# One activation table set, ten row gathers issued together, and attention scores copied out of PSUM with their maximum

### Which function is being tuned?

```
h = rms(x) * (1 + scale1) + shift1
p = h @ w_in                       # columns for three groups of heads
q, k = rms(q), rms(k); latent tokens: axial rotary, and 128 cached keys more
o_attn = softmax(q k^T / 8) v      # 8 query heads on 2 key heads
o_h = gated linear recurrence, both directions, then rms and gate
o_ft = 2-D DFT over positions and channels, then a linear map
x = x + gate1 * (concat(o_attn, o_h, o_ft) @ w_out)
h2 = rms(x) * (1 + scale2) + shift2
router: best group of 4, best 2 of its 4 experts, two weights per token
x = x + gate2 * sum over the two experts of weight * mlp_e(h2)
```

### Which lines change?

It has three parts.

1. ACT loads the table set `natural_log_exp_and_others` once at the start, a set for Silu once before the expert tiles of each layer, and the first set again after the last expert tile's DMA is issued. No other loads are left.
2. In attention DVE's instruction on each head's scores writes them, negated, from PSUM to `scr`, and their minimum (the negated maximum) to `st`. ACT's Exp reads them there with scale -1 and works in place. PE's next scores wait for `sc_max`. There are three pairs of buffers `PBUF` in place of two. The wait for a buffer to be transposed moves from ACT's Exp to that DVE instruction.
3. In the combine `y1` and `y2` have a buffer for each of the five tiles (`y1` over `pT`, where the expert tiles' buffers were). POOL issues all ten gathers at once; ACT weighs ahead (three tiles before the first output in the last layer); DVE makes the sum of tile t + 1 before the update with tile t.

Cut to its core, in the order of the file: the buffers, POOL (L498, L540), ACT (L587 and after), DVE (L997, L1281) and PE (L1440).

```diff
-PBUF = ((4, 5), (8, 9))
+PBUF = ((4, 5), (8, 9), (2, 3))
...
-        y1 = scr_flat[:, 2048:4096].rearrange("p (b d) -> p b d", b=2)
-        y2 = scr_flat[:, 4096:6144].rearrange("p (b d) -> p b d", b=2)
+        y1 = pT_flat[:, 0:TT * D].rearrange("p (t d) -> p t d", t=TT)
+        y2 = scr_flat[:, 0:TT * D].rearrange("p (t d) -> p t d", t=TT)
...
@@ -498,6 +500,8 @@
                             pool.wait_ge(qk_ok, 5 * (l + 1))
+                            pool.wait_ge(pt_ps, 2 * (l * NPAIR + 17) + 2)
+                            pool.wait_ge(pc_ps, samples(l, 17))
...
@@ -540,14 +544,9 @@
                 for t in range(TT):
-                    n = l * TT + t
-                    if n >= 2:
-                        pool.wait_ge(y_sum, n - 1)
                     for c, dst in enumerate((y1, y2)):
-                        if t >= 2 and c == 1:
-                            pool.wait_ge(yt_ps, n - 1)
-                        pool.indirect_dma_start(dst[:, t % 2, :], None, y_dram,
+                        pool.indirect_dma_start(dst[:, t, :], None, y_dram,
...
@@ -587,6 +586,7 @@
+            nc.scalar.preload_act_table_set(EXP_LN)
             act.wait_ge(par_sb, 1)
...
                             act.wait_ge(sc_max, 2 * n + b + 1)
-                            if i >= 2:
-                                act.wait_ge(pt_ps, 2 * (n - 2) + b + 1)
-                                if (i - 2) % TT != 0:
-                                    act.wait_ge(pc_ps, samples(l, i - 2))
-                            A_(scr[:, PBUF[i % 2][b], 0:w], ps[:, 1024 * b:1024 * b + w], ACT.Exp, bias=st[:, i % 3, 4 * b:4 * b + 1],
+                            probs = scr[:, PBUF[i % 3][b], 0:w]
+                            A_(probs, probs, ACT.Exp, scale=-1.0, bias=st[:, i % 3, 4 * b:4 * b + 1],
                                accum_out=st[:, i % 3, 4 * b + 1:4 * b + 2]).then_inc(sc_exp, 1)
...
+                nc.scalar.preload_act_table(ACT.Silu)
...
+                nc.scalar.preload_act_table_set(EXP_LN)
...
-                    weigh(0)
+                    for t in range(3):
+                        weigh(t)
                     for t in range(TT):
-                        if t + 1 < TT:
-                            weigh(t + 1)
+                        if t + 3 < TT:
+                            weigh(t + 3)
                         output(t)
...
@@ -997,9 +999,13 @@
                             if i >= 3:
-                                dve.wait_ge(sc_norm, 2 * (n - 3) + b + 1)
-                            V.tensor_reduce(st[:, i % 3, 4 * b:4 * b + 1], ps[:, 1024 * b:1024 * b + w], AX_X, ALU.max,
-                                            negate=True).then_inc(sc_max, 1)
+                                dve.wait_ge(pt_ps, 2 * (n - 3) + b + 1)
+                                if (i - 3) % TT != 0:
+                                    dve.wait_ge(pc_ps, samples(l, i - 3))
+                            V.tensor_tensor_reduce(out=scr[:, PBUF[i % 3][b], 0:w], in0=ps[:, 1024 * b:1024 * b + w],
+                                                   in1=tri[:, 0:1].to_broadcast([P, w]), op0=ALU.add, op1=ALU.min,
+                                                   scale=-1.0, scalar=BIG,
+                                                   accum_out=st[:, i % 3, 4 * b:4 * b + 1]).then_inc(sc_max, 1)
...
@@ -1281,11 +1288,16 @@
+                def total(t):
+                    dve.wait_ge(y_w, l * TT + t + 1)
+                    V.scalar_tensor_tensor(y2[:, t, :], y2[:, t, :], wgt[:, t, 1:2], y1[:, t, :], ALU.mult, ALU.add).then_inc(y_sum, 1)
+
+                total(0)
                 for t in range(TT):
...
-                    dve.wait_ge(y_w, n + 1)
-                    V.scalar_tensor_tensor(y2[:, j, :], y2[:, j, :], wgt[:, t, 1:2], y1[:, j, :], ALU.mult, ALU.add).then_inc(y_sum, 1)
+                    if t + 1 < TT:
+                        total(t + 1)
...
@@ -1440,7 +1452,7 @@
                         if i >= 1:
-                            pe.wait_ge(sc_exp, 2 * n)
+                            pe.wait_ge(sc_max, 2 * n)
```

More of the change, by code:

```diff
@@ L96 @@
 HEAD_TILE = {(h, t): 4 * h + t if t < 4 else 8 + h for h in range(2) for t in range(TT)}
+EXP_LN = "natural_log_exp_and_others"
 CONSTS = ("ident", "ones", "restart", "lvl", "blockones", "rot", "cosT", "sinT", "tri", "dft64", "tileno",
@@ L324, in build_program @@
         dn_sb = sem("dn_sb"); y_out = [sem(f"y_out{i}") for i in range(2)]
-        y_in = [sem(f"y_in{i}") for i in range(2)]; y_w = sem("y_w"); y_sum = sem("y_sum"); yt_ps = sem("yt_ps"); x_new = sem("x_new")
+        y_in = [sem(f"y_in{i}") for i in range(TT)]; y_w = sem("y_w"); y_sum = sem("y_sum"); yt_ps = sem("yt_ps"); x_new = sem("x_new")
         fin_ps = sem("fin_ps"); fin_sb = sem("fin_sb"); fin_out = sem("fin_out")
@@ L542, in _ @@
                 for t in range(TT):
-                    n = l * TT + t
-                    if n >= 2:
-                        pool.wait_ge(y_sum, n - 1)
                     for c, dst in enumerate((y1, y2)):
-                        if t >= 2 and c == 1:
-                            pool.wait_ge(yt_ps, n - 1)
-                        pool.indirect_dma_start(dst[:, t % 2, :], None, y_dram,
-                                                bass.IndirectOffsetOnAxis(ap=slot_i[:, t, c:c + 1], axis=0)).then_inc(y_in[t % 2], 16)
+                        pool.indirect_dma_start(dst[:, t, :], None, y_dram,
+                                                bass.IndirectOffsetOnAxis(ap=slot_i[:, t, c:c + 1], axis=0)).then_inc(y_in[t], 16)
         @block.scalar
@@ L819, in _ @@
                 act.dma_start(y_dram[(MT - 1) * P:MT * P, :], yb[:, j, :]).then_inc(y_out[j], 16)
+                nc.scalar.preload_act_table_set(EXP_LN)
                 def weigh(t):
-                    act.wait_ge(y_in[t % 2], 32 * nth(l, TT, t))
-                    A_(y1[:, t % 2, :], y1[:, t % 2, :], ACT.Copy, scale=wgt[:, t, 0:1]).then_inc(y_w, 1)
+                    act.wait_ge(y_in[t], 32 * (l + 1))
+                    A_(y1[:, t, :], y1[:, t, :], ACT.Copy, scale=wgt[:, t, 0:1]).then_inc(y_w, 1)
                 def output(t):
@@ L1231, in _ @@
                     if l > 0 and c == 0:
-                        all_of(dve, y_in, l - 1, TT, 32)
+                        for t in range(TT):
+                            dve.wait_ge(y_in[t], 32 * l)
                     seq(V.tensor_copy(slot_i[:, :, c], R(380 + 5 * c, 5)))
@@ L1462, in _ @@
                                 pe.wait_ge(pt_act if b == 0 else pt_dve, n)
-                            probs = scr[:, PBUF[j % 2][b], :]
+                            probs = scr[:, PBUF[j % 3][b], :]
                             for s in range(1 if j % TT == 0 else 4):
@@ L1470, in _ @@
                             for b in range(2):
-                                last = nc.tensor.transpose(bank(6, P, b * P), scr[:, PBUF[j % 2][b], NS:], ident[:])
+                                last = nc.tensor.transpose(bank(6, P, b * P), scr[:, PBUF[j % 3][b], NS:], ident[:])
                             last.then_inc(pc_ps, 1)
@@ L1721, in _ @@
                         last = nc.tensor.transpose(ps[:, 1024 * (t % 2) + k * P:1024 * (t % 2) + (k + 1) * P],
-                                                   y2[:, t % 2, k * P:(k + 1) * P], ident[:])
+                                                   y2[:, t, k * P:(k + 1) * P], ident[:])
                     last.then_inc(yt_ps, 1)
```

1 line of the change is left out of this document (removed).

### What did one profiled run look like?

How to read it: one execution, slowest core, us unless ns; L and a number is a source line. 1 busy time by engine, 2 the same in 40 slices (tenths; PEclk the granted TensorE clock), 3 DMA queues, 4 the chain that set the end, 5 groups by cost and what they waited for, 6 DMA issues and landing times.

```text
span 1919.6 us, 25027 instructions
## 1 busy us (share of the span) xinstructions
PE 1644.2 (86%) x10386; PEld 1182.7 (62%) x10386; DVE 683.1 (36%) x1202; ACT 432.2 (23%) x750; POOL 315.2 (16%) x303
## 2 busy tenths in 40 slices
PE   6999977877998999999659898778779859999993
PEld 3556655656555688888435555556555458888873
DVE  1283255665013222211146722557631231222123
ACT  3232345222013100000043233542210310000002
POOL 4000167331000100000010001763200000000001
PEclk9999999887998899999869899999879969999995
DMA  8912100431024899999922121003400058999965
GB/s 249 310 44 66 45 26 1 133 100 35 23 66 148 298 346 363 370 369 350 309 66 44 44 66 47 1 23 112 111 1 0 0 219 308 363 364 365 371 254 167
DMA packets 143496, 315.69 MB, mean 164 GB/s; under 512 B 25024, under 2 KB 99192, under 8 KB 130456
## 3 DMA queue, kind: packets, MB, share of 16 engines
q1 hardware_dynamic: 120240, 241.88, 37.3%
q0 software_dynamic: 11104, 37.26, 5.4%
q10 hardware_dynamic: 12040, 34.95, 4.6%
HBM read 279.46 MB, written 34.60 MB: 164 GB/s over the span
## 4 chain that ended last, share of the span: by engine, by line
PE 76%; DVE 12%; ACT 5%; issue 3%; DMA 3%; ACTq 0%; POOL 0%; DVEq 0%
PE ps L1311 19%; PE ps L1698 19%; PE ps L1712 9%; PE ps L1350 4%; ACT scr L565 4%; PE ps L1547 3%; PE ps L1427 3%; PE ps L1682 2%; PE ps L1450 2%; PE ps L1465 2%; DVE scr L936 2%; PE ps L1340 2%; PE ps L1607 1%; PE ps L1721 1%; PE ps L1357 1%
## 5 line engine op out<-in xcount | busy, mean ns | idle before, releaser
L1698 PEld LDWEIGHTS ps<-hT,ring 128*128 128x128 f32 x3200 | 369.2, 194 | 26.4 <-issue 22.0
L1698 PE MATMUL ps<-hT,ring 128*128 128x128 f32 x3200 | 370.0, 277 | 3.4 <-ACT hT L565 3.4
L1311 PE MATMUL ps<-hT,ring 128*128 128x512 f32 x960 | 270.4, 443 | 20.9 <-DVE pT L982 12.6
L1311 PEld LDWEIGHTS ps<-hT,ring 128*128 128x128 f32 x960 | 150.3, 196 | 143.4 <-issue 130.2
L565 ACT ACTIVATE pT<-ps 128x256 f32<-128x256 f32 (+3 forms) x74 | 33.5, 458 | 675.0 <-PE ps L1698 491.3
L1712 PE MATMUL ps<-ring,pT 128*128 128x512 f32 x400 | 179.6, 592 | 0.0
L532 POOL DMA_INDIRECT pT<-h_rows,slot_tok x50 | 47.1, 943 | 788.5 <-PE ps L1682 427.0
L493 POOL TENSOR_SCALAR scr<-scr,st 128x640 f32<-128x640 f32 (+1 forms) x80 | 129.1, 1626 | 70.2 <-DVE st L991 70.2
L1311 PE MATMUL ps<-pT,ring 128*128 128x512 f32 (+1 forms) x512 | 139.0, 434 | 1.7 <-ACT pT L565 1.7
L1273 DVE TENSOR_TENSOR pT<-ps,pT 128x256 f32<-128x256 f32 x50 | 21.2, 425 | 327.5 <-ACT pT L565 327.5
L1712 PEld LDWEIGHTS ps<-ring,pT 128*128 128x128 f32 x400 | 72.3, 190 | 72.7 <-issue 72.7
(11 more groups left out here) (214 smaller groups left out, 2000.8 us busy)
## 6 DMA issues: line engine op xcount, KB each, us to landing
ring<-in_w_gate_dram SPq DMA_DIRECT2D x50, 1024.0 KB, 7.5
ring<-in_w_up_dram SPq DMA_DIRECT2D x50, 1024.0 KB, 7.8
ring<-in_w_down_dram SPq DMA_DIRECT2D x50, 1024.0 KB, 7.0
ring<-in_w_ada_dram SPq DMA_DIRECT2D x48, 1024.0 KB, 5.5
y_rows<-pT ACTq DMA_DIRECT2D x50, 512.0 KB, 7.9
ring<-in_w_in_dram SPq DMA_DIRECT2D x14, 1024.0 KB, 7.4
h_rows<-scr ACTq DMA_DIRECT2D x10, 512.0 KB, 2.6
ring<-in_w_in_dram SPq DMA_DIRECT2D x16, 256.0 KB, 4.6
```

The source lines that it names most:

```text
L1311: ins = mm(out[:, a:b], lhs, rhs[:, a:b], start=start, stop=stop, **kw)
L1698: last = mm(bank(2 + j, P, at + c * P), w[:, k, c * P:(c + 1) * P], xk[:, j, k, :], start=(k == 0), stop=(k == KC - 1))
```

### How fast was the old version?

| | |
|---|---|
| median of 3 runs | 1917.9 us (1912.36 to 1919.61) |
| profiled execution, its own time | 1921.38 us |
| its span | 1919.6 us |
| PE busy | 1644.2 us, 86% of the span |
| DVE busy | 683.1 us, 36% |
| ACT busy | 432.2 us, 23% |
| POOL busy | 315.2 us, 16% |
| chain that ended last, by engine | PE 76%, DVE 12%, ACT 5%, issue 3%, DMA 3% |

### What did the forecast say?

Bound by attention's loop over PE, DVE and ACT, a combine chain without overlap, and exposed table loads. Loads 9.1, combines 8.5 and 13.5, attention 24 sum to 55.1 us off the median 1917.9: 1863 us, range 1850 to 1883.

### Did it help?

The edit saved 3.1% of the run time.

| | before | changed |
|---|---|---|
| median, us (4 runs each) | 1918.76 (1912.36 to 1920.57) | 1861.11 (1850.54 to 1862.07) |
| ratio, 95% interval | | 0.9691 (0.9668 to 0.9715) |
| measured again (9 and 5 runs) | 1919.83 (1912.32 to 1924.99) | 1853.48 (1852.57 to 1861.88) |
| ratio there | | 0.9670 (0.9648 to 0.9692) |
| profiled execution's own time, and span | 1921.38, 1919.6 | 1862.07, 1860.3 |

The kernel became 3.1% faster, 57.7 us by the medians; the prediction was 1863.0. The profiled execution of either kernel is among the slowest of these runs.

A forecast was written before the change was run, and what follows sets the result against it.

The forecast's parts named there:

- Attention: Attention, both layers: waiting for both Exps leaves the scores loop, POOL becomes the bound; 12.0 us per layer, 24 in all.
- I keep one gap as there is now: Attention: of POOL's idle 16.0 us per layer, 4.0 stay (2.6 in groups, the rest while the pipeline fills), leaving 12.0.
- The price of the copy: Attention: DVE's copy of a head's scores with their minimum takes 1.0 us, a pair 2.0 instead of 1.55.
- Combine 0: Combine of layer 0: DVE's sums and updates become the limit, 3.37 us per tile, ending at 976.1 instead of 984.65; 8.5 us.
- Combine, last: Combine of the last layer: pairs of rows come 3.52 us apart, end at 1902.9 instead of 1916.41; 13.5 us.
- Then PE is the limit: Last combine: after the first update, PE's output tiles (1.69 us) and transposes (1.98) in turn set the pace to 1898.4.
- the bound for that case: Last combine: the gain would be 14.7 us if DVE alone were the limit.
- Table loads: Heads and norms: seven of the 50 loads that disappear are on the chain, 1.30 us each; 9.1 us.
- the copy at half rate: Rival, attention: DVE's copy takes 1.49 us, attention gains nothing, 1887 us in all; chance 0.10.
- gathers that do not stay in flight: Rival, combines: ten gathers are held or arrive over 5.4 us per pair, 22 us lost, 1885 us; chance 0.06.
- DVE as the bound: Rival, attention: a far slower copy makes DVE the bound and the kernel slower, from 1.95 us per head; chance 0.04.

The follow-up runs named there:

- the two runs in which the old code took 86.5 and 86.7 us: Kernel before with the hand-placed table loads only, 1909.0 us (0.9944), and kernel before with the new combine only, 1897.7 us (0.9867).
- the tables alone: Kernel before with only the three table loads placed by hand; 1909.0 us, 0.9944 of the kernel before.
- the run with the copy twice: Changed kernel with a second, unused instruction of the copy's shape per head from the third pair on; 1894.6 us, 0.9891 of the kernel before.

### Why was the prediction right?

That the total came so close is in part luck. Between the two traces attention and the combines gave 7.7 us more than predicted, and the other stretches and the start 3.5 less; and the changed kernel's own median was 1861.1 at first and 1853.5 when measured again.

**Attention** was the largest term, and its mechanism held: the Exps leave the loop of scores, POOL becomes the bound, "with PE right behind". Its size was low by 2.6 us in layer 0 and 3.0 in layer 1. The step is "I keep one gap as there is now, 0.68, in each group (2.6 in 3.8 groups) and two more while the pipeline fills, 4.0 in all". The gaps between the wide normalisings are 0.70 + 0.80 + 0.80 = 2.30, 1.7 less, and none is added while the pipeline fills; the first wide one starts 1.53 behind the narrow one instead of 2.34, 0.8 less: 12.0 + 1.7 + 0.8 = 14.5, and 14.6 was measured. Part of the idle time that went was there because of PE's clock, which the prediction did not ask about. The first fifth of attention 0 before and after (the clock is the third number from the end):

```profile
245.18:262.15 16.97, 9.32 (x48) 5.42 (x50) 7.43 (x19) 6.90 (x20) 9.83 (x7) 0.80 0.22 70
```
```profile
247.07:261.12 14.05, 10.00 (x78) 6.54 (x80) 9.60 (x34) 8.71 (x23) 10.52 (x8) 1.00 0.27 84
```

The granted clock is 0.80 before and 1.00 after, and 0.61 in the two runs in which the old code took 86.5 and 86.7 us; in the rest of the stage it is 1.00 in all of them. In that first group POOL's gaps before the change, 2.34, 0.56, 2.28 and 0.68, are 1.7 more than in a later one (2.56, 0.23, 0.68 and 0.68). So, as an estimate, 1.7 of the 14.6 us go with the clock. At one clock, 1.00, a group gains 3.38 (20.28 less 16.90). What holds the clock up in the new code was not tested.

The price of the copy, 1.0 us, was also too high (0.75 per head), which cost nothing, since the loop stayed hidden. Whether it stays hidden is where the risk lay: with 1.5 us per head it does not, and that was shown.

**Combine 0**: 8.5 predicted, 9.1 in the one execution and 8.5 in the other. DVE without a gap was right; a tile takes 3.27 us instead of 3.37.

**Combine, last**: 13.5 predicted, 15.0 and 14.5 measured. The step that did not hold is "Then PE is the limit, with three output tiles at 1.69 and three tiles of transposes at 1.98". The rows show PE's work falling from 1.97 to 1.04 within the stage, and DVE as the limit to the end; the bound for that case was 14.7. Rows also come faster than 3.52 us apart, by ACT's weighings:

```profile
1835.12 1.15 ACT L564 ACTIVATE pT<-pT,wgt 128x1024 f32<-128x1024 f32 x1 [7.85 <-DMA scr<-y_rows,slot_i]
1838.53 1.15 ACT L564 ACTIVATE pT<-pT,wgt 128x1024 f32<-128x1024 f32 x1 [2.27 <-DMA scr<-y_rows,slot_i]
1841.19 1.15 ACT L564 ACTIVATE pT<-pT,wgt 128x1024 f32<-128x1024 f32 x1 [1.51 <-DMA scr<-y_rows,slot_i]
```

They start 3.41 and 2.66 us apart. The fall from 1.97 to 1.04 is PE's clock: it is granted at 0.50 up to 1845.0 us, at 0.75 on the mean from there to 1850.0 and at 1.00 behind that, while in the combine of layer 0 it stays at 0.50 from 945.8 to 961.1. Why it rises in the one and not in the other was not tested.

**Table loads**: 9.1 predicted, 9.8 as the difference of means over all runs, 10.8 (6 to 15) by the run with the tables alone. Each single load behaves as the row said, 1.28 and no more. Where one execution shows less, the clock of PE is the cause, as in the first head's norm of layer 0, before and after:

```profile
396.41 1.35 PE L1311 MATMUL ps<-scr,c_blockones 128*128 128x512 f32 x4 [0.80 <-ACT scr L565]
...
397.80 0.80 ACT L565 ACTIVATE scr<-ps,eps_t 128x640 f32<-128x640 f32 x1
398.61 1.28 ACT L565 ACT_TABLE_LOAD   x1
399.90 0.74 ACT L565 ACTIVATE scr<-scr 128x640 f32<-128x640 f32 x1
```
```profile
383.51 2.50 PE L1323 MATMUL ps<-scr,c_blockones 128*128 128x512 f32 x4 [0.80 <-ACT scr L564]
...
386.04 0.79 ACT L564 ACTIVATE scr<-ps,eps_t 128x640 f32<-128x640 f32 x1 [2.59 <-PE ps L1323]
386.87 0.74 ACT L564 ACTIVATE scr<-scr 128x640 f32<-128x640 f32 x1
```

The load between Ln and Exp is gone, but the sums of squares ahead of them take 2.50 us on PE instead of 1.35, and of the load's 1.28 us only 0.13 are left. Before the change the same four products took 2.50 us as well, in the norm of the second head:

```profile
463.32 2.50 PE L1311 MATMUL ps<-scr,c_blockones 128*128 128x512 f32 x4 [0.80 <-ACT scr L565]
```

The granted clock is 1.00 (2.4 GHz) during the four products that take 1.35 us and 0.50 (1.2 GHz) during those that take 2.50, before and after. So this is one clock level against the other, and not a new price in the program. The Trainium skill (ScalarE: Activation LUTs, What ACT_TABLE_LOAD costs) adds a drain of about 1.38 us to each switch; the rows between Ln and Exp leave no room for it, and the time of the tables alone does not ask for it.

**The rivals** fell each by its own row: the copy at half rate (0.82 us), gathers that do not stay in flight (in layer 0 ten go out 1.24 us apart, from 934.88 to 946.06, their pairs are weighed 2.5 to 3.4 apart, and the chain waits for DVE and not for rows), and DVE as the bound, which by the prediction needed 1.95 us per head. That last point lies lower than the prediction had it: it counted 1.5 us for the narrow pair, which takes 3.99 in the run with the copy twice.

### What carries over to other kernels?

A loop over engines gets shorter only when all its turns are opened: here the release of PE without a buffer to release into gave nothing, and the buffer without the release gave a quarter. Rows that come early and sums that use them were alike in layer 0, where either alone gave 2 of 9 us at most; at the end either gave about half. Price each half alone before calling one of them worthless, and ask from which price on a hidden instruction stops being hidden. Compare stages that end on the same instruction, because changes of PE's clock elsewhere move a single execution by several us and hide terms of that size.

### What was not expected of the hardware?

The accumulator of DVE is read out in 0.08 us while the next instruction already runs, so that copying 640 columns out of PSUM with their minimum (0.75 us from start to start) costs no more than their maximum alone (half of 1.55 in the earlier trace rows).

In programs that differ there by their table loads at most, the stretch from the end of attention 0 to the first product of the expert tiles (as defined above) took 321.8 to 334.4 us in the fourteen executions listed here, and the start 241.0 to 247.1, while the expert tiles kept to 279.8 to 280.3. PE's granted clock within that first stretch differs between them, as in the rows of the first head's norm; what sets it was not tested.
